# Dilated attention computed in packs: a new order for the second pack, the near planes' shift and the weighted values

### What is the reference?

```python
qkv = (x @ w_qkv).reshape(B, S, 3, 3, 16, 64)          # group, q/k/v, head, width
for g, (window, dil) in enumerate(((128, 1), (512, 4), (2048, 16))):
    # query t sees t + j*dil with |j| <= window/(2*dil)
    scores = einsum('bdhnqe,bdhnke->bdhnqk', q, k) * 64 ** -0.5 - slope * distance
    scores = where(valid, scores, -1e30)
    lse = logsumexp(scores, axis=-1)
    o_g = einsum('bdhnqk,bdhnke->bdhnqe', exp(scores - lse), v)
wts = softmax(stack(lses), axis=0)
y = sum(wts[..., None] * stack(outs), axis=0).reshape(B, S, 1024) @ w_out
```

### What does the change do?

On VectorE the sums of weights of a pack are split in two steps, (0, 3) and (1, 2), and the add of order 2 comes between them in the second and third pack; the subtraction of the far planes goes ahead of the second pack's third low part, that of the near planes from ahead of the third pack's sums to behind the second pack's last add; the additions of the exponentials, formerly spread, come together after the third pack's low parts. On ScalarE the exponentials move accordingly. On TensorE the weighted values of the far planes stay behind the second pack, those of the near planes go into the third pack ahead of its sixth product, and the sums of the weights go from the third pack into the first value unit, ahead of the scores.

```diff
--- before.py
+++ after.py
@@ -1409,6 +1409,7 @@
                         widen(p)
                     if t == 27:
                         weigh(p, False)
+                    if t == 32:
                         weigh(p, True)
                     if t == 38:
                         sum_weights(p)
@@ -1428,6 +1429,8 @@
                             if k == KD - 1:
                                 m.then_inc(s_unit, 1)
                         if (j, k) == (6, 3):
+                            if p:
+                                second_part(p - 1, 38)
                             scores(p, 0)
                             scores(p, 1)
                         if (j, k) == (7, 3):
@@ -1486,11 +1489,10 @@
                     if g == 0:
                         second_part(p - 1, 9)
 
+                    if g == 2:
+                        second_part(p - 1, 32)
                     pe.wait_ge(B["snap"], 3 * m + 3)
                     product(bank_q, 2, 1, x_src, KH, tokens(1), False, True).then_inc(B["prod"], 1)
-                    if g == 2:
-                        second_part(p - 1, 38)
-
                     pe.wait_ge(s_lo, u + 2)
                     pe.wait_ge(B["add"], 3 * m + 2)
                     product(bank_p, 3, 0, combined(3), 0, every, False, True).then_inc(s_unit, 2)
@@ -1513,6 +1515,7 @@
                 begin(nxt, 0, range(3, 7))
                 begin(nxt, 1, range(0, 4))
                 second_part(KD - 1, 27)
+                second_part(KD - 1, 32)
                 begin(nxt, 1, range(4, 7))
                 second_part(KD - 1, 38)
                 begin(nxt, 2, range(KD - 1))
@@ -2316,8 +2319,8 @@
                 high(1, 0, 1)
                 high(1, 0, 2)
                 for p in range(1, KD):
+                    high(p, 0, 3)
                     snap(p, 0, 1)
-                    high(p, 0, 3)
                     high(p, 1, 0)
                     snap(p, 0, 3)
                     store(p - 1, 2)
@@ -2328,14 +2331,14 @@
                     high(p, 1, 3)
 
                     snap(p, 1, 1)
+                    weights(p - 1, False)
                     high(p, 2, 0)
                     snap(p, 1, 3)
                     snap(p, 1, 4)
                     high(p, 2, 1)
-                    weights(p - 1, False)
                     high(p, 2, 2)
+                    last_sum(p, 1)
                     weights(p - 1, True)
-                    last_sum(p, 1)
                     high(p, 2, 3)
 
                     snap(p, 2, 1)
@@ -2345,10 +2348,10 @@
                     value_high(p, 7)
                     value_high(p, 8)
                     last_sum(p, 2)
-                    reciprocal(p - 1)
 
                     if p + 1 < KD:
                         high(p + 1, 0, 0)
+                        reciprocal(p - 1)
                         take(p, 6)
                         high(p + 1, 0, 1)
                         store(p, 0)
@@ -3541,12 +3545,18 @@
                 def load_of(u):
                     dve.wait_ge(s_load[u % RING], (u // RING + 1) * 16)
 
-                def weight_sums(p, g):
+                def sums(p, g, made_of):
 
                     m, u = attend_pack(p, g), st["u0"] + 9 * p + 2 * g
                     a, b = u % RING, (u + 1) % RING
                     blocks = raw[:, :, :, :].rearrange("p s (b k) n -> p (s b) (k n)", b=2)
                     made = m_sum1[:, :, :, :].rearrange("p b k n -> p b (k n)")
+                    if made_of == (1, 2):
+                        dve.wait_ge(B["sum"], 4 * m + 2)
+                        dve.tensor_tensor(made[:, 2], made[:, 3], blocks[:, 2 * a], ALU.add).then_inc(B["sum"], 1)
+                        dve.wait_ge(B["sum"], 4 * m + 3)
+                        dve.tensor_tensor(made[:, 1], made[:, 2], blocks[:, 2 * a + 1], ALU.add).then_inc(B["sum"], 1)
+                        return
                     load_of(u)
                     load_of(u + 1)
                     past(dve, B["lo"], 2 * m)
@@ -3557,10 +3567,6 @@
                     else:
                         dve.tensor_tensor(made[:, 3], blocks[:, 2 * b + 1], blocks[:, 2 * b], ALU.add).then_inc(B["sum"], 1)
                         dve.tensor_tensor(made[:, 0], blocks[:, 2 * a], blocks[:, 2 * b], ALU.add).then_inc(B["sum"], 1)
-                    dve.wait_ge(B["sum"], 4 * m + 2)
-                    dve.tensor_tensor(made[:, 2], made[:, 3], blocks[:, 2 * a], ALU.add).then_inc(B["sum"], 1)
-                    dve.wait_ge(B["sum"], 4 * m + 3)
-                    dve.tensor_tensor(made[:, 1], made[:, 2], blocks[:, 2 * a + 1], ALU.add).then_inc(B["sum"], 1)
 
                 def weight_low(p, g, step):
 
@@ -3705,48 +3711,51 @@
                 dve.wait_ge(s_tab, 3 * 16)
                 ahead(6)
                 scored_far(0)
-                weight_sums(1, 0)
+                sums(1, 0, (0, 3))
+                sums(1, 0, (1, 2))
                 scored_near(0)
                 weight_low(1, 0, 0)
                 weight_low(1, 0, 1)
                 weight_low(1, 0, 2)
                 for p in range(1, KD):
+                    sums(p, 1, (0, 3))
                     weight_low(p, 0, 3)
-                    weight_sums(p, 1)
                     add_sum(p, 0, 2)
+                    sums(p, 1, (1, 2))
                     tops(p - 1)
                     weight_low(p, 1, 0)
                     add_sum(p, 0, 5)
                     weight_low(p, 1, 1)
                     add_sum(p, 0, 6)
+                    shift(p - 1, False)
                     weight_low(p, 1, 2)
-                    shift(p - 1, False)
                     weight_low(p, 1, 3)
 
+                    sums(p, 2, (0, 3))
                     add_sum(p, 1, 2)
-                    shift(p - 1, True)
-                    weight_sums(p, 2)
+                    sums(p, 2, (1, 2))
                     weight_low(p, 2, 0)
                     add_sum(p, 1, 5)
                     weight_low(p, 2, 1)
                     add_sum(p, 1, 6)
+                    shift(p - 1, True)
                     weight_low(p, 2, 2)
-                    total(p - 1, 1)
                     weight_low(p, 2, 3)
+                    for plane in (1, 2, 3):
+                        total(p - 1, plane)
 
                     add_sum(p, 2, 2)
                     value_low(p, 6)
-                    total(p - 1, 2)
                     add_sum(p, 2, 5)
+                    add_sum(p, 2, 6)
                     value_low(p, 7)
-                    total(p - 1, 3)
-                    add_sum(p, 2, 6)
                     value_low(p, 8)
 
                     if p + 1 < KD:
-                        weight_sums(p + 1, 0)
+                        sums(p + 1, 0, (0, 3))
+                        sums(p + 1, 0, (1, 2))
+                        weight_low(p + 1, 0, 0)
                         normalise(p - 1)
-                        weight_low(p + 1, 0, 0)
                         scored_far(p)
                         weight_low(p + 1, 0, 1)
                         scored_near(p)
```

### What does the profiler show before the change?

How to read it: one execution, slowest core, us unless ns; L and a number is a source line. 1 busy time by engine, 2 the same in 40 slices (tenths; PEclk the granted TensorE clock), 3 DMA queues, 4 the chain that set the end, 5 groups by cost and what they waited for, 6 DMA issues and landing times. The chain is left out here.

```text
span 3455.6 us, 65714 instructions
## 1 busy us (share of the span) xinstructions
PE 3383.1 (98%) x25107; PEld 3156.8 (91%) x25107; DVE 2526.8 (73%) x3722; ACT 1727.8 (50%) x2636; POOL 136.1 (4%) x130
## 2 busy tenths in 40 slices
PE   9999999999999999999999999999999999999998
PEld 8998899989998988888899989999999998799987
DVE  6886888877887777777788865557786367867863
ACT  4553655535554544444555535545555344455552
POOL 0100202000200200000002000000000000000000
PEclk9999999999999999999999999999999999999999
DMA  4333223332333222222223332112223221122232
GB/s 141 108 110 111 88 83 110 111 108 86 110 109 110 88 80 80 68 74 86 74 93 103 113 100 74 65 64 68 92 97 104 88 79 44 37 74 93 97 104 80
DMA packets 89676, 311.33 MB, mean 90 GB/s; under 512 B 10816, under 2 KB 15296, under 8 KB 89472
## 3 DMA queue, kind: packets, MB, share of 16 engines
q1 hardware_dynamic: 89056, 307.19, 27.1%
q0 software_dynamic: 416, 1.29, 0.1%
HBM read 306.34 MB, written 2.10 MB: 89 GB/s over the span
## 5 line engine op out<-in xcount | busy, mean ns | idle before, releaser
L860 PE MATMUL ps<-x_hi,w_hi 128*128 128x264 f32 (+2 forms) x1840 | 572.5, 311 | 2.6 <-ACT pair L2827 0.9
L860 PE MATMUL ps<-x_hi,w_lo 128*128 128x264 f32 (+2 forms) x1840 | 562.8, 306 | 0.0
L860 PE MATMUL ps<-x_lo,w_hi 128*128 128x264 f32 (+2 forms) x1840 | 561.9, 305 | 0.0
L860 PE MATMUL ps<-h_hi,w_hi 128*128 128x264 f32 (+3 forms) x1296 | 410.8, 317 | 5.4 <-DVE h_lo L3139 2.0
L860 PE MATMUL ps<-h_hi,w_lo 128*128 128x264 f32 (+3 forms) x1296 | 399.8, 308 | 0.0
L860 PE MATMUL ps<-h_lo,w_hi 128*128 128x264 f32 (+3 forms) x1296 | 399.1, 308 | 0.0
L860 PEld LDWEIGHTS ps<-x_hi,w_hi 128*128 128x128 f32 x1840 | 347.1, 189 | 31.9 <-issue 10.2
L860 PEld LDWEIGHTS ps<-x_hi,w_lo 128*128 128x128 f32 x1840 | 347.7, 189 | 14.8
L860 PEld LDWEIGHTS ps<-x_lo,w_hi 128*128 128x128 f32 x1840 | 346.3, 188 | 15.8
L2932 DVE TENSOR_TENSOR w_lo<-raw,w_hi 128x1024 fp32r<-128x1024 f32 x214 | 260.9, 1231 | 110.9 <-ACT w_hi L1792 106.9
L955 PE MATMUL ps<-t_hi,w_hi 128*128 128x256 f32 x1152 | 322.6, 280 | 0.0
(11 more groups left out here) (415 smaller groups left out, 8849.3 us busy)
## 6 DMA issues: line engine op xcount, KB each, us to landing
raw<-wstream SPq DMA_DIRECT2D x577, 512.0 KB, 3.3
res<-xT SPq DMA_DIRECT2D x8, 256.0 KB, 7.5
out<-res SPq DMA_DIRECT2D x8, 256.0 KB, 2.2
near_bias<-consts POOLq DMA_DIRECT2D x1, 512.0 KB, 4.0
g_chunk<-consts POOLq DMA_DIRECT2D x1, 264.0 KB, 3.1
g_keep<-consts POOLq DMA_DIRECT2D x1, 256.0 KB, 3.2
par<-params SPq DMA_DIRECT2D x1, 232.5 KB, 7.5
far_bias<-consts POOLq DMA_DIRECT2D x1, 128.0 KB, 2.6
```

The costliest lines, as they stand in the source:

```text
L860: m = pe.matmul(ps[:, bank, 0:n], w[:, slot, wt, :], x[:, k, c0:c0 + n], start=first and q == 0, stop=last and q == 2)
```

### How fast was the old version?

| | before |
|---|---|
| time, median of 3 runs | 3456.55 us (3456.31 to 3456.84) |
| the profiled execution: time, span | 3457.38 us, 3455.6 us |
| TensorE (PE) busy | 3383.1 us (98%) |
| VectorE (DVE) busy | 2526.8 us (73%) |
| ScalarE (ACT) busy | 1727.8 us (50%) |
| attention with packs, one pair | about 61 us, seven times |

### What happened to the run time?

Change in run time: -1.1%.

| | before | after |
|---|---|---|
| time, median of 4 runs | 3456.7 us (3456.31 to 3458.26) | 3420.11 us (3418.38 to 3420.74) |
| the profiled execution's span | 3455.6 us | 3418.9 us |
| TensorE busy, whole span | 3383.1 us | 3373.7 us |
| waits of TensorE for qk and over_keys in the stage | 27.2 us | 0.2 us |
| mean granted clock of TensorE | 0.995 | 0.998 |

The ratio is 0.9893 (95% interval 0.9875 to 0.991), 36.6 us faster. The forecast was 3434.5 us with a range from 3429 to 3443, so the gain was larger than the range allowed.

What follows compares the result with a forecast made beforehand. TensorE was taken to bound the kernel where the change acts; seven periods each winning 3.85 us of waits less 0.7 us of added cost gave 22 us, so 3456.55 - 22 = 3434.5 us, range 3429 to 3443.

Steps and rivals of the forecast that it cites:

- TensorE bounds the stage and only its waits can be won: In a 61 us head-pair period TensorE is busy 57.15 us, so only 3.85 us of waits can be won.
- the first wait ends with the near subtraction moved: Before the second pack's last product, the 2.36 us wait for VectorE's add into qk goes; 1.22 us more margin.
- the second wait ends too, by moving the sums of the weights: Before the sums of the weights, the wait of about 1.5 us for the last addition into over_keys goes.
- ScalarE's tight spots (0.6 us): Far exponentials before high(p,2,0) and snap(p,1,3) cost 0.2 us; near ones make TensorE's third-pack third product wait 0.4 us.
- one more switch between kinds of products (0.1 us): On TensorE, one more switch between kinds of products costs 0.1 us a period.
- the slower outcome that the prediction named: Add, near subtraction, near exponentials and snap delay the third pack's third product: 4.8 us wait, 3463 us; slower 0.03.
- its own other case of 3429.5 us: If ScalarE keeps up entirely, the whole kernel gains 27 us and takes 3429.5 us.

### Why was the prediction wrong in its size?

**The main cause.** The change gained 36.6 us, 3456.7 to 3420.11. Some 27 us are two waits of TensorE for VectorE that went away in each of seven pairs of heads (2.36 us for an addition into qk, 1.49 us for one into over_keys), and about 8 us are TensorE's clock, which no longer falls around the first of them. The prediction had the first part and not the second. With the first wait of the old kernel merely filled with needless products, the time fell from 3456.92 to 3448.28 us, with no useful work moved and no result ready earlier; in five of the seven pairs TensorE's granted clock rose from 0.97 to 1.00, and the pairs make 7.8 us of the 8.6.

**That TensorE bounds the stage and only its waits can be won.** This step failed in its second half. The first half was right: VectorE was busy for 46.9 us and ScalarE for 29.6 of an undisturbed pair of 62.8 us. The second half took the busy time (57.15 us in a window of 61 us) for work that cannot shrink, though the row that it was read from shows a granted clock of 0.97. In five of seven pairs TensorE fell from 2.4 to 1.2 GHz for 3.4 us, 0.3 to 1.3 us after the 2.36 us wait ended, and such a pair, where its edges held no other work, took 64.3 to 64.5 us in place of 62.8. After the change none did, and the busy time of the seven pairs fell from 417.94 to 409.88 us, of which some 7.5 us are the clock. (The 61 us was a window that had been chosen, and not a pair's true length of 62.8 to 64.5 us; the idle time read from it, 3.85 us, was right all the same.) By the Trainium skill, page "TensorE: Matmul & The Clock Gate", section "Terms", the penalty of throttled time is about that time multiplied by (1 - K/N), K/N being the granted share of the clock. The trace agrees roughly: five stretches of 3.41 us at a granted clock of 0.5 in the profiled run of before would make 5 x 3.41 x 0.5 = 8.5 us, an estimate, against the 7.8 us that these pairs lost with the wait filled.

**That the first wait ends with the near subtraction moved.** Right, with less to spare than said. The add into qk now ends at 1409.17 and the product that needs it starts at 1409.75, with no wait: 0.58 us of margin, where 1.22 us had been put. With that subtraction alone put back, TensorE waited 11.1 us again and the kernel took 3433.69 us, 13.6 us more.

**That the second wait ends too, by moving the sums of the weights.** Right, and worth a little more than said. With the sums of the weights moved alone, the kernel took 3439.56 us, 17.4 us less than before: a pair without slow stretch lost 1.73 us, of which 1.49 are the wait and 0.24 busy time. The rest came from slow stretches, two pairs in place of five. Part of the busy time belongs to the wait: a wait of 1.5 us for qk, brought back with nothing else changed on TensorE, raised the busy time of a pair from 58.87 to 59.09 us. The move also saved a switch between kinds of products, and no run parts the two.

**That ScalarE's tight spots (0.6 us) and one more switch between kinds of products (0.1 us) cost 0.7 us a pair.** Mis-sized in the first part: there is no wait for ScalarE in the pairs. The switch did cost something: with the weighted values joined again a pair was busy for 58.73 us in place of 58.87, although it then held a wait. An undisturbed pair went from 62.80 to 58.87 us, 3.93 us, where the two waits make 3.85. The exponentials started at 1411.92, before the subtraction had ended, so that subtraction, exponentials, high part and snap took from 1410.75 to 1415.53, and TensorE, busy with the far values and two products, did not ask before 1416.12. The same 0.6 us to spare is why the slower outcome that the prediction named, with this chain falling wholly on the third product, did not come about. This term withheld 7 x 0.7 = 4.9 us; without it the forecast would have been its own other case of 3429.5 us, and less the 8 us of the clock that is about 3421.5.

**Whether the split of the weighted values matters.** Yes, for the near ones: put back right behind the far ones, they made TensorE wait 0.85 us a pair (1.2 in the first), 6.4 us in all, and the kernel took 3426.43 us, 6.3 us more.

**The sum.** 27.2 us less of idle time and 8.1 us less of busy time are the 35.3 us of the seven pairs. The remaining 1.3 us lie outside these pairs, where the profiled run of before had one more slow stretch of the clock (at 2332.6 us) than that of after; whether the change has a part in that was not tried.

**What stays open.** Why the same wait for qk brought a slow stretch in five pairs and not in two. The seven waits of one execution are alike (2.36 to 2.43 us), so their length does not decide it; the moment at which a wait falls may, which is not shown. With the other wait, some 15 us later, taken away, two pairs were left with one in place of five. Either there was too little idle time in the pair, or the waits fell at other moments, since a pair then takes 61.07 us in place of 62.8; no run separates the two. Nor was it tried which of the other moves the change needs: the sums of weights made in two steps, the subtraction of the far planes taken earlier, and the additions brought together.

### What carries over to other kernels?

Before pricing a wait of TensorE, read the granted clock of the stretch behind it: here each wait of 2.36 us cost its own length and, in five of seven cases, about 1.6 us more that the profile counted as busy time. Where a long operation stands ahead of a result that TensorE needs sooner, as the near subtraction (2.21 us) stood ahead of the add into qk, move it behind that result, and split whatever consumer would now wait for the operation moved.

### What did the hardware show that was not expected?

- TensorE's clock fell around single waits of 2.4 us, with the engine busy for more than 10 us on either side. In the kernel before it fell when TensorE was already working again, 0.3 to 1.3 us after the wait; with the sums of the weights moved it fell 0.1 to 0.2 us before the wait ended. With the waits of 1.49 us alone, seven pairs had none. With the near subtraction put back, the wait of 1.94 us was followed by a fall and the six of 1.50 to 1.57 us were not.
- Needless products in place of a wait of 2.36 us gained 8.6 us (ratio 0.9975, interval 0.9965 to 0.9985), though the engine that got them bounds the stage.
- A slow stretch of 3.4 us at half the clock cost a pair 1.5 to 1.7 us (62.8 against 64.29 to 64.46).
- A wait cost about 0.2 us beyond its idle time: with the same products in the same order, a pair with a wait of 1.5 us was busy for 59.09 us and one without for 58.87.
- Joining the near weighted values to the far ones made a pair's busy time 0.14 us shorter (58.73 against 58.87), although a wait of 0.85 us came with it.
